# Gathers of two experts for 64 tokens, products in two 64-column tiles, batches of four

### What does this kernel compute?

```python
def peer(h, w_pq, sub_keys, expert_u, expert_v):
    q = (t @ w_pq).reshape(T, PEER_HEADS, 2, PEER_HALF)
    s = jnp.einsum('thpd,hpkd->thpk', q, sub_keys).astype(jnp.float32)
    sv, si = lax.top_k(s, PEER_TOPK)
    cand = sv[:, :, 0, :, None] + sv[:, :, 1, None, :]
    cv, ci = lax.top_k(cand.reshape(T, PEER_HEADS, PEER_TOPK * PEER_TOPK), PEER_TOPK)
    i1 = jnp.take_along_axis(si[:, :, 0], ci // PEER_TOPK, axis=-1)
    i2 = jnp.take_along_axis(si[:, :, 1], ci % PEER_TOPK, axis=-1)
    idx = i1 * N_KEYS + i2
    gates = jax.nn.softmax(cv, axis=-1)
...
        u = expert_u[ib]
        hid = jax.nn.gelu(jnp.einsum('td,thkd->thk', tb, u).astype(jnp.float32), approximate=False) * gb
        return jnp.einsum('thk,thkd->td', hid.astype(tb.dtype), expert_v[ib])
```

### What was edited?

A gather now brings two experts for each of 64 tokens: partitions 0 to 63 hold one expert of these tokens, 64 to 127 the next. So the tokens are copied in advance into tiles in which 64 tokens stand twice (hrep), and the chosen indices and gates, first made with 128 tokens on the partitions, are regrouped by four small products against columns of the identity and copied out of PSUM. TensorE's weights are 128x64 instead of 128x128 diagonals, and the two halves of the tokens go to PSUM partitions 0 to 63 and 64 to 127. GpSimd multiplies the gates into a 0/1 pattern once a tile (gated), and ScalarE scales that by the gelu. Gathers, scalings and products go in batches of four; a batch waits until the batch two before is used. The loop over the heads is unrolled. Each query product is cut to 256 tokens and the query work lies in the first two tiles of a head; key scores follow in the second and third. The first head has no shortened start for its first tile any more.

```diff
MH, MHD = 4, 256
 TOPK = 16
+W = 64
+ROWS = P // W
 NKEYS = 128
...
+        homes = ((b[14], b[14] + D), (b[15], b[15] + D), (w + KD * T, w + KD * T + D), (b[12], b[13]))
+        self.hrep = [[at(col, D) for col in pair] for pair in homes]
...
+        self.pick = at(c + 160, 2, TOPK)
+        self.small = at(c + 192, 64)
+        c += 256
+        self.idx = [at(c + 16 * i, TOPK).bitcast(U32) for i in range(2)]
+        self.gate = [at(c + 32 + 16 * i, TOPK) for i in range(2)]
+        self.dot = [at(c + 64 + 16 * i, TOPK) for i in range(2)]
+        self.act = [at(c + 96 + 16 * i, TOPK) for i in range(2)]
+        c += 128
+        self.spot = [at(c + 4 * W * i, 4, W) for i in range(2)]
+        c += 8 * W
+        self.gated = [at(c + TOPK * W * i, TOPK, W) for i in range(2)]
+        c += 2 * TOPK * W
...
+            sp.wait_ge(S["mo_ps"], N_MO)
+            for t in range(NT):
+                sp.wait_ge(S["htok"], t + 1)
+                for j in range(ROWS):
+                    for q in range(ROWS):
+                        sp.dma_start(m.hrep[t][j][W * q:W * (q + 1), :],
+                                     m.htok[W * j:W * (j + 1), t, :]).then_inc(S[f"hrep{t}"], 16)
...
+UNITS = PH * NT
+GATHERS = 4
+BATCHES = TOPK // GATHERS
...
-            pool.memset(m.small[:, 32:34], 0.0).then_inc(S["pool_in"], 1)
-            pool.wait_ge(S["pool_in"], 1)
-            with pool.Fori(0, PH) as h:
-                for t in range(NT):
-                    for k in range(TOPK):
-                        if k == 0:
-                            pool.wait_ge(S["idx"], NT * h + t + 1)
-                        if k % 2 == 0:
-
-
-                            pool.wait_ge(S["pool_in"], per_head // 2 * h + TOPK // 2 * t + k // 2 + 1)
-                            pool.wait_ge(S["slot_free"], per_head * h + TOPK * t + k + 2)
-                            pool.tensor_tensor(m.small[:, 34:35], m.small[:, 32:33], m.small[:, 33:34],
-                                               ALU.add).then_inc(S["pool_in"], 1)
-                        pool.indirect_dma_start(m.ring[k % slots], None, dram["experts"], bass.IndirectOffsetOnAxis(
-                            ap=m.idx[:, t, k:k + 1], axis=0)).then_inc(S[f"ring{k % slots}"], 16)
+            for n in range(UNITS):
+                pool.wait_ge(S["route"], n + 1)
+                for b in range(BATCHES):
+                    if BATCHES * n + b >= 2:
+                        pool.wait_ge(S["used"], BATCHES * n + b - 1)
+                    for c in range(GATHERS * b, GATHERS * (b + 1)):
+                        pool.indirect_dma_start(m.ring[c % slots], None, dram["experts"], bass.IndirectOffsetOnAxis(
+                            ap=m.idx[n % 2][:, c:c + 1], axis=0)).then_inc(S[f"ring{c % slots}"], 16)
+                    if b == 0:
+                        pool.tensor_tensor(m.gated[n % 2], spread(idw, 1, TOPK), spread(m.gate[n % 2], 2, W),
+                                           ALU.mult).then_inc(S["gated"], 1)
 
...
+            def query(head, half, p, ks):
+                        if half == 0:
+                            pe.wait_ge(S[f"pq_in{p}"], 16 * (head + 1))
+                        if p == 0 and (head > 0 or half > 0):
+                            pe.wait_ge(S["q"], 2 * head + half)
+                    last = pe.matmul(ps[:, Q, 256 * p:256 * (p + 1)], m.pslab[p][:, k, :],
+                                     m.tT[:, k, 256 * half:256 * (half + 1)], start=(k == 0), stop=(k == KD - 1))
+            def key_scores(head, half):
+                pe.wait_ge(S["q"], 2 * head + half + 1)
+                if head > 0:
+                    pe.wait_ge(S["sc"], 2 * (head - 1) + half + 1)
+                for t in range(2):
+                        last = pe.matmul(ps[:, SC + half, 256 * t + P * p:256 * t + P * (p + 1)],
+                                         m.qp[:, p, P * t:P * (t + 1)], m.skT[:, 2 * head + p, :], start=True, stop=True)
+                last.then_inc(S["sc_ps"], 1)
+            def regroup(n):
+                pe.wait_ge(S["pick"], n + 1)
+                if n > 0:
+                    pe.wait_ge(S["route"], n)
+                per = TOPK // ROWS
+                for j in range(ROWS):
+                    for q in range(ROWS):
+                        last = pe.matmul(ps[W * q:W * (q + 1), QUAD, 2 * per * j:2 * per * (j + 1)],
+                                         m.ident[:, W * j:W * (j + 1)], m.pick[:, :, per * q:per * (q + 1)],
+                last.then_inc(S["quad_ps"], 1)
+            def experts(n, b):
+                pe.wait_ge(S["spot"], BATCHES * n + b + 1)
+                if b == 0 and n >= 2:
+                    pe.wait_ge(S["acc_free"], n - 1)
+                for k in range(GATHERS // ROWS):
+                    for half in range(2):
+                        for j in range(ROWS):
+                            i = ROWS * k + j
+                            last = pe.matmul(ps[W * j:W * (j + 1), ACC + 2 * (n % 2) + half, :],
+                                             m.spot[b % 2][:, i, :],
+                                             m.ring[(GATHERS * b + i) % slots][:, D + 512 * half:D + 512 * (half + 1)],
+                                             start=(b == 0 and k == 0), stop=(b == BATCHES - 1 and k == GATHERS // ROWS - 1))
+                last.then_inc(S["used"], 1)
+            for half in range(2):
+                    query(0, half, p, range(KD))
+                key_scores(0, half)
+            for n in range(AHEAD):
+                regroup(n)
+            for n in range(UNITS):
+                h, t = n // NT, n % NT
+                for b in range(BATCHES):
+                    if h + 1 < PH:
+                        if t < 2:
+                            query(h + 1, t, b // 2, range(4 * (b % 2), 4 * (b % 2) + 4))
+                        if t > 0 and b == 1 and t < 3:
+                            key_scores(h + 1, t - 1)
+                    experts(n, b)
+                if n + AHEAD < UNITS:
+                    regroup(n + AHEAD)
...
+            for half in range(2):
+                query(0, half)
+                key_scores(0, half)
+            for n in range(AHEAD):
+                gates(n)
+            for n in range(UNITS):
+                h, t = n // NT, n % NT
+                for b in range(BATCHES):
+                    g = BATCHES * n + b
+                    c = slice(GATHERS * b, GATHERS * (b + 1))
+                    act.wait_ge(S["dot"], g + 1)
+                    act.activation(m.act[n % 2][:, c], m.dot[n % 2][:, c], ACT.Gelu).then_inc(S["gelu"], 1)
+                    act.wait_ge(S["gelu"], g + 1)
+                    if b == 0:
+                        act.wait_ge(S["gated"], n + 1)
+                    if g >= 2:
+                        act.wait_ge(S["used"], g - 1)
+                    for i in range(GATHERS):
+                        last = act.activation(m.spot[b % 2][:, i, :], m.gated[n % 2][:, GATHERS * b + i, :], ACT.Copy,
+                                              scale=m.act[n % 2][:, GATHERS * b + i:GATHERS * b + i + 1])
+                    last.then_inc(S["spot"], 1)
+                    if h + 1 < PH and b == 1 and 0 < t < 3:
+                        key_scores(h + 1, t - 1)
+                    if h + 1 < PH and b == 3 and t < 2:
+                        query(h + 1, t)
+                    if b == 2 and n + AHEAD < UNITS:
+                        gates(n + AHEAD)
+                    if h == PH - 1 and t > 0 and b == 2:
+                        square(t - 1)
+                    if h == PH - 1 and t > 0 and b == 3:
+                        root(t - 1)
...
+            def settled(n):
+                per = TOPK // ROWS
+                v = ps[:, QUAD, 0:2 * TOPK].rearrange("p (j a k) -> p a k j", j=ROWS, a=2)
+                dve.wait_ge(S["quad_ps"], n + 1)
+                if n >= 2:
+                    dve.wait_ge(S[f"ring{slots - 1}"], 16 * TOPK // slots * (n - 1))
+                    dve.wait_ge(S["gated"], n - 1)
+                dve.tensor_copy(m.idx[n % 2].rearrange("p (k j) -> p k j", k=per), v[:, 0, :, :])
+                dve.tensor_copy(m.gate[n % 2].rearrange("p (k j) -> p k j", k=per), v[:, 1, :, :]).then_inc(S["route"], 1)
+            def add(n):
+                t = n % NT
+                dve.wait_ge(S["used"], BATCHES * (n + 1))
+                last = dve.tensor_tensor(m.x2[:, t, :], m.x2[:, t, :],
+                                         ps[:, ACC + 2 * (n % 2):ACC + 2 * (n % 2) + 2, :].rearrange("p a b -> p (a b)"),
+                                         ALU.add)
+                last.then_inc(S["acc_free"], 1)
...
+            for n in range(AHEAD):
+                for piece in range(4):
+                    choose(n, piece)
+                settled(n)
+            for n in range(UNITS):
+                h, t = n // NT, n % NT
+                if h == 0:
+                    dve.wait_ge(S[f"hrep{t}"], 16 * ROWS * ROWS)
```

(213 more changed lines are left out.)

32 lines of the change are left out of this document (2 added, 30 removed).

### What does the profiler show before the change?

One profiled execution on the slowest core, in us unless ns is written; L12 is line 12 of the kernel. 1 busy time (PEld: TensorE's weight loads), 2 busy tenths in 40 slices (PEclk: granted clock), 3 DMA queues, 4 the chain that ended last, 5 costly groups with the idle time before them and its releaser, 6 DMA issues.

```text
span 2168.2 us, 21659 instructions
## 1 busy us (share of the span) xinstructions
PE 1697.7 (78%) x6588; PEld 947.8 (44%) x6588; DVE 1277.4 (59%) x2969; ACT 608.3 (28%) x1385; POOL 890.5 (41%) x850
## 2 busy tenths in 40 slices
PE   7998787779979687697787768769778786877775
PEld 6776677776757333233233323323323332332332
DVE  2334945542052676666756757766676676777664
ACT  4435323333222222222222222222232222222232
POOL 4223422313301354455535535444553553544552
PEclk9999989889899898899999999999998999999999
DMA  5211400003301799999989989998997998999997
GB/s 194 78 59 59 155 1 2 2 2 141 120 20 39 283 411 373 367 359 374 422 325 408 386 329 402 387 383 354 384 422 309 414 383 332 385 383 391 410 413 298
DMA packets 84329, 594.06 MB, mean 274 GB/s; under 512 B 9584, under 2 KB 9584, under 8 KB 14224
## 3 DMA queue, kind: packets, MB, share of 16 engines
q0 software_dynamic: 73728, 536.90, 60.9%
q1 hardware_dynamic: 10512, 56.12, 7.2%
HBM read 588.79 MB, written 4.19 MB: 273 GB/s over the span
## 4 chain that ended last, share of the span: by engine, by line
issue 32%; POOL 29%; DMA 2%; PE 2%; DVE 2%; POOLq 1%; ACT 0%; DVEq 0%; ACTq 0%
POOL arena L1457 23%; POOL arena L1455 5%; DMA arena<-experts,arena 2%; PE ps L1507 1%; DVE arena L1678 1%; POOLq L1454 0%; PE ps L1489 0%; POOLq L1453 0%; DVEq L1603 0%; ACT arena L1576 0%; DVE arena L1609 0%; ACT arena L1571 0%; PE ps L1478 0%; DVE arena L1611 0%; DVE arena L1610 0%
## 5 line engine op out<-in xcount | busy, mean ns | idle before, releaser
L1507 PE MATMUL ps<-arena 128*128 128x512 f32 x2048 | 999.4, 638 | 339.1 <-ACT arena L1576 339.0
L1507 PEld LDWEIGHTS ps<-arena 128*128 128x128 f32 x2048 | 400.1, 202 | 926.1 <-ACT arena L1576 471.4
L1678 DVE CUSTOM_DVE_ANT_0 arena<-arena 128x1024 f32<-128x1024 f32 x512 | 617.5, 1224 | 230.6 <-DMA arena<-experts,arena 194.2
L1457 POOL DMA_INDIRECT arena<-experts,arena x512 | 572.6, 1118 | 115.0 <-issue 78.7
L1455 POOL TENSOR_TENSOR arena<-arena 128x1 f32<-128x1 f32 x256 | 120.3, 470 | 635.0 <-PE ps L1507 615.7
L1571 ACT ACTIVATE arena<-arena 128x2 f32<-128x2 f32 x256 | 51.9, 203 | 822.4 <-DVE arena L1678 822.4
L1576 ACT ACTIVATE arena<-arena 128x128 f32<-128x128 f32 x512 | 178.1, 394 | 81.6 <-DVE arena L1682 72.9
L1682 DVE TENSOR_TENSOR arena<-arena 128x2 f32<-128x2 f32 x256 | 41.3, 161 | 140.5 <-ACT arena L1571 140.5
L307 POOL TENSOR_TENSOR w_lo<-slab,w_hi_mem 128x2048 fp32r<-128x2048 f32 x11 | 50.3, 4579 | 173.6 <-ACT w_hi_mem L298 173.6
L953 POOL TENSOR_TENSOR arena<-arena 128x512 f32<-128x512 f32 x40 | 56.3, 1414 | 145.9 <-DVE arena L1023 123.8
L1469 PE MATMUL ps<-arena 128*128 128x512 f32 x224 | 103.0, 592 | 0.0
(11 more groups left out here) (296 smaller groups left out, 2181.5 us busy)
## 6 DMA issues: line engine op xcount, KB each, us to landing
slab<-w_in SPq DMA_DIRECT2D x9, 1024.0 KB, 4.8
arena<-w_pq SPq DMA_DIRECT2D x16, 512.0 KB, 7.7
arena<-experts,arena POOLq DMA_INDIRECT x512, 10.0
slab<-w_mk SPq DMA_DIRECT2D x4, 1024.0 KB, 4.8
slab<-w_mv SPq DMA_DIRECT2D x4, 1024.0 KB, 4.9
slab<-w_out SPq DMA_DIRECT2D x4, 1024.0 KB, 4.9
slab<-w_mq SPq DMA_DIRECT2D x4, 1024.0 KB, 4.8
slab<-w_mo SPq DMA_DIRECT2D x4, 1024.0 KB, 5.0
```

The costliest lines, as they stand in the source:

```text
L1457: pool.indirect_dma_start(m.ring[k % slots], None, dram["experts"], bass.IndirectOffsetOnAxis(ap=m.idx[:, t, k:k + 1], axis=0)).then_inc(S ...
L1507: last = pe.matmul(ps[:, 2 * (t % 2) + half, :], m.diag[:, k % 4, :], m.ring[k % slots][:, D + 512 * half:D + 512 * (half + 1)], start=(k ...
L1678: last = dve.tensor_tensor_reduce(u, u, m.htok[:, t, :], 1.0, 0.0, ALU.mult, ALU.add, m.dot[:, TOPK * t + k:TOPK * t + k + 1])
```

### How fast was the old version?

| what | value |
|---|---|
| median of three runs (lowest, highest) | 2169.1 us (2164.18, 2175.19) |
| span of the profiled execution | 2168.2 us |
| PE, DVE, ACT, POOL busy over the span | 78%, 59%, 28%, 41% |
| gathered by q0 (software_dynamic) | 536.90 MB in 512 gathers |
| one dot over 1024 columns, DVE (L1678) | 1224 ns mean, x512 |
| one diagonal 128x128, ACT (L1576) | 394 ns mean, x512 |
| one product 128x512, PE (L1507) | 638 ns mean, x2048 |
| one gather's issue on POOL (L1457) | 1118 ns mean, x512 |

### What happened to the run time?

New time over old: 1.0505, so slower.

The changed kernel takes 2280.1 us (median of four runs, 2276.9 to 2280.6) against 2167.3 us for the kernel before in the same comparison: 1.0505 times as long, 95% interval 1.0482 to 1.0528. It is slower by about 113 us.

A forecast was written before the change was run, and what follows sets the result against it. Transfers were taken to set the pace, with 422 GB/s as the floor: 2169 us, less 139 for holes, plus 35 for small holes and 8 for start and end, gave 2073 us, 8 in 10 between 2030 and 2145.

The forecast's parts named there:

- The holes at the head's turns: Around the loop's turn and where key scores are made: 110 us lost over seven turns, of 139 us in all, nearly closed.
- Two column tiles side by side: On TensorE: two 64-column tiles should run at the same time, 128 such products taking 5.5 us together, 43 ns each.
- Its eight products ... some 3.4 us: On TensorE after a batch's gelu and scalings: the batch's eight products were priced at some 3.4 us.
- From the end of the products to the last landing of the new four: Asking for a batch's slots again: 0.3 us, 2.9 us to first data, then 9.9 us for four gathers at 422 GB/s.
- 35 us for small holes: In the gathering: coarse reuse in batches of four, new data barely in time after 9.5 us, was to cost 35 us.
- 6 us for the later first gather: At the start of gathering: the first gather now waits for the gates and the regrouping, costing 6 us.
- 2 us for the end: At the end of the gathering: a coarser end was to cost 2 us.
- The way to slower that I named: Column tiles take turns on a slow PE: wait 3.1 us longer, batch about 11.3 us, end near 2210 us; slower 0.16.

### Why was the prediction wrong?

**The main cause.** The change hands slots back in batches of four out of eight, so only one other batch of four is there to keep the transfers going while a batch is landed, worked off and asked for again. That lap measures 24.0 us in the changed kernel, and two batches of transfers last only 19.9 us at 422 GB/s; the rest is time in which too little is under way. In one lap of the trace the queue moved 125 GB/s for 4 us and 352 for 8, and only then 421. With batches of two and all else of the change, the kernel took 2060.7 us instead of 2280.1. The kernel before with nothing but its asking turned from twos to fours took 2289.8 us instead of about 2167. One run puts the cause in this change, the other shows that it works alone.

**The holes at the head's turns close, 110 to 139 us: right in this change, but only to be had without the coarse batches.** The forecast was that unrolling the heads and spreading the query work would close the places at which the kernel before moved 98 GB/s for 12 us (each turn of the loop) and 284 for 20 us (key scores). Where the third head begins, the changed kernel moved 360 GB/s. With batches of two the gathering took 1320 us instead of 1435, 115 us less, at 413 GB/s, and the kernel came to 2060.7 us. In the trace before, DVE stood 4.6 us at the loop's turn with nothing that the profile shows to wait for, and the first eight records of products after it took 6.54 us. The row of DVE, with its idle time in brackets:

```profile
1093.59 1.23 DVE L1678 CUSTOM_DVE_ANT_0 arena<-arena 128x1024 f32<-128x1024 f32 x1 [4.57 <-issue]
```

Which part of the unrolling and spreading closed the hole was not tried. The Trainium skill's page "Runtime: NRT & Kernel Launch", section "Instruction fetch mechanics", says that a taken branch out of the fetched window stalls the engine for a fetch. The 4.6 us would fit that; no run here isolates it.

**Two column tiles side by side: right.** 16 records (a record is one matmul entry of the profile) of half width took 3.65 us at the upper level of the clock, where before 8 records of full width took 3.70. The Trainium skill's page "TensorEngine Tiling (Array Packing)", section "Key Properties", states that different tiles can run weight loads and products in parallel; the trace agrees.

**"Its eight products ... some 3.4 us": the first of two steps that failed.** The prediction gave TensorE 3.4 us for a batch. A batch of four gathers has eight products in the code. Each float32 product of 512 columns stands as two records in the profile: the kernel before has 1024 in its code and 2048 in its page. The price came from a row of the kernel before, eight records in 6.54 us after an idle time. That was therefore two gathers' worth, not four. A batch has 16 records, and they took 5.6 us in the mean, 5.1 to 6.0 in the chain. The term was 2.2 us too small. The forecast lap was 9.5 us from the landing to the next data and 9.9 us of transfer, 19.4 us, against 19.9 for two batches: barely in time. With 5.6 us for the products it is 21.6 us and too late. But 64 x (21.6 - 19.9) = 109 us of holes in place of 35 would have made 2147 us, still faster than before. So this term alone does not make the kernel slower.

**From the end of the products to the last landing of the new four: the second step that failed, and the larger one.** The prediction had 0.3 us, 2.9 us to first data and 9.9 us of transfer at full rate, 13.1 us. In the chain it was 1361.44 - 1345.57 = 15.9 us, and 17.1 and 16.4 us in the laps before and after. The four issues on POOL start 3.8 to 4.2 us apart from first to last, and the last needs another 10.6 to 12.7 us. It was not the other batch in front: in the lap with 15.9 us the queue moved only 125 GB/s from 1345 to 1349 us, around the first requests, and 352 until 1357, with these four under way. The full rate that the term assumed came only once the next batch had been asked for, and that batch then shared it. Some 16.4 us instead of 13.1 is 3.3 us more, where the products had cost 2.2. With both terms the lap is 1.25 + 0.2 + 1.1 and 0.1 of small gaps, 5.6 and some 16.4: 24.6, where 24.0 are measured. The Trainium skill's page "DMA: Bandwidth & Descriptors", section "Anatomy of one DMA — SWDGE (gpsimd) path", fits one such DMA as 2.0 us plus its bytes over 436 GB/s. For one gather that is an estimate of 4.4 us; the shortest here was 5.3 us from the start of its issue to landing, of which the issue itself took 0.9. Counted with the issue, the measurement decides.

**35 us for small holes: this is where the miss landed.** The figure was put without a sum. The gathering without its losses was 1434.6 - 139 = 1296 us; it took 1534.2, so the holes were worth 239 us and not 35. They are the laps that the two terms above make too long. They ate the gain of 139 us and 100 us more.

**6 us for the later first gather, 2 us for the end: 7.1 and 0.2 us.** Both are near enough; the regrouping is cheap.

**The way to slower that I named** was tiles that take turns. It did not happen; the mechanism behind it, a lap longer than the other batch's transfers, did, through the count of the products and the slower landing.

### What carries over to other kernels?

When a ring feeds a transfer-bound stage, time the whole lap of one slot group: landing, work, signal, asking for all its members, landing again. It must be shorter than the transfers of all groups in the ring together, with room to spare, and the transfer in it must not be priced at the full rate when a group is alone in the queue. Here 24.0 against 19.9 us made 113 us more, and half-size groups in the same ring turned it into 106 us less. Count the records of a product before you price it by a row, and remember that a stage which unloads TensorE may get a slower clock for what is left.

### What did the runs show of the hardware?

- Less work for TensorE made each record slower: with seven of eight second-half products left out the mean went from 867 to 999 ns (granted clock 0.75 and 0.67), and more work, placed in the idle time, took it to 696 ns (clock 0.92). So of the 2.5 us that the left-out products had taken in a batch 1.8 were saved.
- With that added work a batch still took 5.35 us after 3.3 us without work, and 3.65 us after 0.4 and 0.9 us.
- In one lap of the changed kernel four gathers of 1.05 MB under way alone moved 352 GB/s over 8 us; with the next batch asked for as well it was 421 over 12 us.
- Gathers that bring two experts for 64 tokens reached the same 422 to 425 GB/s in undisturbed windows as those that bring one for 128; over the whole stage it was 413 with batches of two.
